# Stick-breaking attention with a pooling branch on eight cores: second multiplies on Pool, spread cache loads, merge weights kept, gate loads four deep

**Profile.** How to read it: one execution, slowest core, us unless ns; L and a number is a source line. 1 busy time by engine, 2 the same in 40 slices (tenths; PEclk the granted TensorE clock), 3 DMA queues, 4 the chain that set the end, 5 groups by cost and what they waited for, 6 DMA issues and landing times.

```text
span 2199.2 us, 33106 instructions; the slowest of 8 cores (2179.4 to 2199.2 us)
## 1 busy us (share of the span) xinstructions
PE 1689.6 (77%) x8524; PEld 766.7 (35%) x8524; DVE 1411.6 (64%) x1627; ACT 924.4 (42%) x1577; POOL 419.2 (19%) x528
## 2 busy tenths in 40 slices
PE   4888987889788978798857766485684577898696
PEld 2433443434333433343423323242242233343242
DVE  3488887989758755532657667475675657762434
ACT  3566765767621122203645546274564540110202
POOL 1311100011025421122311101001101006433030
PEclk9999998999889989899978888798897788999998
DMA  8666878677762179565686878978788773127664
GB/s 210 151 126 144 163 161 147 155 152 145 164 149 48 37 195 270 174 176 172 143 156 110 147 128 155 84 151 158 116 167 113 143 149 87 20 42 178 201 172 148
DMA packets 398240, 313.73 MB, mean 143 GB/s; under 512 B 322416, under 2 KB 322416, under 8 KB 392944
## 3 DMA queue, kind: packets, MB, share of 16 engines
q1 hardware_dynamic: 373632, 214.35, 42.7%
q0 software_dynamic: 24432, 97.27, 24.9%
HBM read 230.75 MB, written 85.38 MB: 144 GB/s over the span
## 4 chain that ended last, share of the span: by engine, by line
PE 36%; DMA 22%; DVE 12%; issue 10%; SPq 7%; ACT 6%; POOL 5%; DVEq 1%; ACTq 0%; POOLq 0%
PE psG L836 9%; DMA AT<-AS 8%; SPq L1364 6%; DVE PS L1106 5%; PE psO L901 5%; DMA gates<-mst 5%; DMA gt<-gates 4%; PE psG L844 4%; POOL S L1304 3%; PE psG L927 3%; PE psG L955 3%; DMA o<-xp 3%; PE psG L827 3%; PE z L860 2%; PE z L927 2%
## 5 line engine op out<-in xcount | busy, mean ns | idle before, releaser
L1106 DVE TENSOR_TENSOR_SCAN PS<-om 128x128 bf16<-128x128 f32 (+7 forms) x260 | 348.9, 1342 | 174.2 <-ACT om L1020 160.0
L836 PE MATMUL psG<-hT,W 128*128 128x512 bf16 (+1 forms) x1728 | 371.1, 361 | 2.9 <-ACT vst L987 1.9
L1020 ACT ACTIVATE om<-z 128x1024 f32<-128x1024 f32 (+7 forms) x404 | 317.8, 787 | 80.6 <-DVE PS L1106 69.3
L860 PE MATMUL z<-kT,qT 128*128 128x512 bf16 (+3 forms) x640 | 184.5, 362 | 215.5 <-ACT AS L1027 201.8
L1106 DVE TENSOR_TENSOR_SCAN PS<-om,PS 128x1024 bf16<-128x1024 f32 x136 | 319.0, 2346 | 36.4 <-ACT om L1020 36.1
L1027 ACT ACTIVATE AS<-z 128x1024 bf16<-128x1024 f32 (+7 forms) x404 | 319.5, 791 | 21.4 <-DMA AT<-AS 21.4
L844 PE MATMUL psG<-hT,W 128*128 128x512 bf16 (+1 forms) x1152 | 271.4, 383 | 3.6 <-DVE GAT L1086 2.8
L1119 DVE TENSOR_TENSOR AS<-AS,PS 128x1024 bf16<-128x1024 bf16 (+7 forms) x404 | 225.9, 560 | 0.4
L836 PEld LDWEIGHTS psG<-hT,W 128*128 128x128 bf16 x1728 | 153.9, 98 | 169.8 <-issue 13.5
L901 PE MATMUL psO<-AT,vtok 128*128 128x512 bf16 (+3 forms) x640 | 144.7, 378 | 85.3 <-DMA AT<-AS 84.1
L1008 ACT ACTIVATE mst<-psG 128x512 f32<-128x512 f32 (+1 forms) x144 | 81.2, 565 | 263.0 <-DMA gates<-mst 157.5
(11 more groups left out here) (117 smaller groups left out, 1977.9 us busy)
## 6 DMA issues: line engine op xcount, KB each, us to landing
gates<-mst SPq DMA_DIRECT2D x128, 256.0 KB, 2.7
gt<-gates SPq DMA_DIRECT2D x64, 512.0 KB, 7.8
xt<-xp SPq DMA_DIRECT2D x32, 512.0 KB, 9.5
v_p<-vst POOLq DMA_DIRECT2D x64, 256.0 KB, 3.9
k_p<-kst SPq DMA_DIRECT2D x64, 256.0 KB, 2.6
W<-w_ab POOLq DMA_DIRECT2D x16, 1024.0 KB, 10.5
o<-xp SPq DMA_DIRECT2D x32, 512.0 KB, 4.6
y_p<-o SPq DMA_DIRECT2D x32, 512.0 KB, 3.0
```

Source lines behind the costliest of these rows:

```text
L836: ins = e.matmul(st.g.bank[:, 0:st.n], lhsT=Wh[st.u.slot][:, kc, j, :], rhs=hT[:, kc, st.t0:st.t0 + st.n], start=kc == 0, stop=kc == KC - 1)
L860: ins = e.matmul(z[:, b0 - p.c0:b1 - p.c0], lhsT=qT[t.h % 2][:, t.i * 128:(t.i + 1) * 128], rhs=kT[t.h % 2][:, b0:b1], start=True, stop=True)
L1020: e.activation(out=om[p.p % 2][:, 0:L], in_=zb[p.p % 2][:, 0:L], func=AF.Sigmoid, scale=-SCALE).then_inc(s_om, 1)
L1106: e.tensor_tensor_scan(out=P_[:, p.c1:p.c0:-1], data0=src_, data1=src_, initial=init, op0=ALU.mult, op1=ALU.bypass).then_inc(s_sc, 1)
```

**Starting point.**

| what | value |
|---|---|
| time, median of 3 runs (lowest to highest) | 2276.31 us (2207.76 to 2282.37) |
| the profiled execution | 2200.77 us |
| its span on the slowest core | 2199.2 us |
| spans of the eight cores | 2179.4 to 2199.2 us |
| mean granted TensorE clock of the cores | 0.904 to 0.910 |
| busy PE / DVE / ACT / Pool | 1689.6 / 1411.6 / 924.4 / 419.2 us |
| the chain that ended last, by engine | PE 36%; DMA 22%; DVE 12%; issue 10%; SPq 7%; ACT 6%; POOL 5% |

**Computes.**

```python
z = jnp.einsum('bqhd,bkhd->bhqk', q, k) * (128 ** -0.5)
mask = kpos[None, :] < qpos[:, None]              # strictly causal
log_beta = jax.nn.log_sigmoid(z)
log_1m = jnp.where(mask, log_beta - z, 0.0)
after = lax.cumsum(log_1m, axis=3, reverse=True) - log_1m
a = jnp.where(mask, jnp.exp(log_beta + after), 0.0)
out = jnp.einsum('bhqk,bkhd->bqhd', a, v)
...
y_a = (att * silu(ga)) @ w_br_a
y_b = (pb * silu(gb)) @ w_br_b
m = sigmoid(mg)[..., :1024] * y_a + sigmoid(mg)[..., 1024:] * y_b
x + m @ w_out                                     # then RMSNorm
```

**Change tried.**

- The multiply of the second piece of each prompt tile of over 1024 keys is emitted on Pool, with a semaphore of its own (`s_mup`). The transposing DMA of the tile and the scan two tiles later wait for both. The multiplies of first pieces, of smaller tiles and of sample tiles stay on DVE.
- The first two cached key loads and first three cached value loads of an odd head's sample tokens were issued together at that head's start; they are issued one at a time, at pieces 4, 8, 12, 16 and 20 of the head before.
- The merge keeps blocks 1, 2 and 3 of the branch weights for the second half of the tokens and loads only block 0 again: five loads per sequence in place of eight.
- The gate buffer `gt` has four slots (three before), `xt` three of its own (a fourth lies over `gt` slot 3 and is used in the first sequence only), and three merge products of side A are started ahead instead of two.
- One of the two U evictions of the pooling stage goes from DVE to ACT.
- The third weight slot's first load is issued after the tenth normed tile instead of at the start; the zeroing of `PS` comes earlier in Pool's order.
- `MUL` and `STORE` are constants; with `STORE = "sp"` the stores stay where they were.

```diff
-    gt = [rb.alloc("gt%d" % i, [128, 2, 512], F32) for i in range(3)]
-    xt = [rb.alloc("xt%d" % i, [128, D], F32) for i in range(4)]
+    gt = [rb.alloc("gt%d" % i, [128, 2, 512], F32) for i in range(4)]
+    xt = [rb.alloc("xt%d" % i, [128, D], F32) for i in range(3)]
+    xt.append(gt[3][:].rearrange("p g t -> p (g t)"))
...
+        def plan_mult(m):
+            m.by = "pool" if MUL == "split" and not m.first and m.t.sample is None else "dve"
+            m.mu = tick("mu_" + m.by)
+            m.t.md, m.t.mp = now("mu_dve"), now("mu_pool")
+            add("mult", p=m)
...
-                caches = [ca for ca in samples if ca.h == h and ca.p.t.s == s]
-                for ca in caches[:2]:
-                    add("ckeys", ca=ca)
-                for ca in caches[:3]:
-                    add("cvalues", ca=ca)
+                soon = [ca for ca in samples if ca.h == h + 1 and ca.p.t.s == s]
+                steps = [("ckeys", 0), ("cvalues", 0), ("ckeys", 1), ("cvalues", 1), ("cvalues", 2)] if soon else []
+                for i, (kind, k) in enumerate(steps):
+                    cache_at[own[4 + 4 * i].p] = (kind, soon[k])
+            if p.p in cache_at:
+                add(cache_at[p.p][0], ca=cache_at[p.p][1])
...
-        gu = [group("dve"), group("dve")]
+        gu = [group("act"), group("dve")]
...
-            for jj in range(4):
+            for jj in (1, 2, 3, 0) if half else (0, 1, 2, 3):
...
-                        own.append(Rec("mg", ..., u=("ab", s, 4 * half + jj), ga=None, gb=None))
+                        own.append(Rec("mg", ..., u=("ab", s, 4 if half and not jj else jj), ga=None, gb=None))
...
-        for m in merges[:3]:
+        for m in merges[:4]:
             add("gload", m=m, av=now("av"), ms=halves("ms"))
...
-    for i in range(3):
+    for i in range(2):
         issue_unit(i, 0)
...
                     if p.first:
                         if t.t > 1:
-                            e.wait_ge(s_mu, tiles[t.t - 2].ps[-1].p + 1)
+                            e.wait_ge(s_mu, tiles[t.t - 2].md)
+                            at_least(e, s_mup, tiles[t.t - 2].mp)
...
+                elif st.kind == "mult" and st.p.by == "pool":
+                    p, t = st.p, st.p.t
+                    a_ = AS[:, t.off + p.c0:t.off + p.c1]
+                    e.wait_ge(s_sg, p.p + 1)
+                    e.wait_ge(s_sc, p.p + 1)
+                    e.tensor_tensor(out=a_, in0=a_, in1=PS[t.t % 2][:, p.c0 + 2:p.c1 + 2], op=ALU.mult).then_inc(s_mup, 1)
...
                 elif st.kind == "T":
                     t = st.t
-                    e.wait_ge(s_mu, t.done)
+                    e.wait_ge(s_mu, t.md)
+                    at_least(e, s_mup, t.mp)
```

More of the change, by code:

```diff
@@ L20 @@
 TRANSPOSE = "dma"
+MUL = "split"
+STORE = "sp"
 class Rec:
@@ L172, in build_nc @@
         units += [("g", s_, 3 - i) for i in range(4)]
-        units += [("ab", s_, i) for i in range(8)]
+        units += [("ab", s_, i) for i in range(5)]
     unit_of = {}
@@ L211, in build_nc @@
     norms = []
+    x_loads = [0, 0, 0, 0]
+    x_prior = [0, 0, 0, 0]
     hT_at = {}
@@ L215, in norm_steps @@
         n = tick("norm") - 1
-        norms.append(Rec("norm", n=n, s=s, src=src, ntok=ntok, tt=tt, zfree=0))
+        slot = n % 4 if s == 0 else n % 3
+        x_loads[slot] += 1
+        norms.append(Rec("norm", n=n, s=s, src=src, ntok=ntok, tt=tt, zfree=0, slot=slot, no=x_loads[slot], prior=x_prior[slot]))
+        x_prior[slot] = n + 1
         hT_at[(s, tt)] = n + 1
@@ L222, in norm_run @@
         k = len(seq_norms)
-        for r in seq_norms[:4]:
+        ahead = 4 if seq_norms[0].s == 0 else 3
+        for r in seq_norms[:ahead]:
             add("xload", r=r)
@@ L227, in norm_run @@
                 add("normA", r=seq_norms[i])
-                if i + 4 < k:
-                    add("xload", r=seq_norms[i + 4])
+                if i + ahead < k:
+                    add("xload", r=seq_norms[i + ahead])
             if 0 < i <= k:
@@ L420, in plan_attention @@
         first = {own[0].p: (own, h) for h, own in enumerate(seq)}
+        cache_at = {}
         due = []
@@ L508, in plan_attention @@
                 m = flat[j - 1]
-                add("mult", p=m)
+                plan_mult(m)
                 if m.final:
-                    m.t.done = m.p + 1
                     if TRANSPOSE == "dma":
@@ L587, in plan_seq @@
                     done = i if i >= 0 else -1
+                    if i == 9:
+                        issue_unit(2, 0)
             v0(done)
@@ L594, in plan_seq @@
             add("vload", s=s, h=h, need=now("av"), no=tick("vl%d" % h), vs=halves("v"))
+        add("pzero", mt=now("mt"), on=now("out"))
         for it in items0:
@@ L621, in plan_seq @@
             own = []
-            for jj in range(4):
+            for jj in (1, 2, 3, 0) if half else (0, 1, 2, 3):
                 for j in (2 * jj, 2 * jj + 1):
                     for (t0, n, samp, fix) in cl[2 * half:2 * half + 2] + (cl[4:] if half else []):
-                        own.append(Rec("mg", m=None, s=s, j=j, t0=t0, n=n, half=half, lt=t0 - half * (T // 2), u=("ab", s, 4 * half + jj), ga=None, gb=None))
+                        own.append(Rec("mg", m=None, s=s, j=j, t0=t0, n=n, half=half, lt=t0 - half * (T // 2), u=("ab", s, 4 if half and not jj else jj), ga=None, gb=None))
             for k, m in enumerate(own):
                 m.m = len(merges) + k
-                m.end = k + 1 == len(own) or own[k + 1].u != m.u
+                m.end = (k + 1 == len(own) or own[k + 1].u != m.u) and (half == 1 or m.u[2] == 0)
             merges += own
@@ L648, in side_b @@
             k = m.m - m_base
[L649 to L652, removed]
+            if k + 4 < len(merges):
+                add("gload", m=merges[k + 4], av=now("av"), ms=halves("ms"))
+        for m in merges[:3]:
+            side_a(m)
         plan_z(pend)
@@ L750, in build_nc @@
         s_mu = sem("s_mu")
+        s_mup = sem("s_mup")
         s_tr = [sem("s_tr%d" % i) for i in range(8)]
@@ L765, in build_nc @@
         s_fix = sem("s_fix")
-        s_gt = [sem("s_gt%d" % i) for i in range(3)]
+        s_gt = [sem("s_gt%d" % i) for i in range(4)]
         s_mt = sem("s_mt")
@@ L880, in tensor @@
                     bank_free(e, st.g)
-                    e.wait_ge(s_mu, st.t.done)
+                    e.wait_ge(s_mu, st.t.md)
                     tb = st.g.bank.bitcast(BF16).rearrange("p (k t) -> p k t", k=8)
@@ L973, in scalar @@
                     n, N = st.r.n, st.r.ntok
-                    x_, h_ = xt[n % 4], hn[n % 2]
-                    e.wait_ge(s_x[n % 4], 16 * (n // 4 + 1))
+                    x_, h_ = xt[st.r.slot], hn[n % 2]
+                    e.wait_ge(s_x[st.r.slot], 16 * st.r.no)
                     if n > 1:
@@ L1008, in scalar @@
                     e.activation(out=mst[st.m % 2][:, 0:st.n], in_=st.g.bank[:, 0:st.n], func=AF.Sigmoid).then_inc(s_ea, 1)
+                elif st.kind == "kstore" and STORE == "act":
+                    k = st.st
+                    e.wait_ge(s_ea, k.g.ev)
+                    if k.small:
+                        e.dma_start(out=k_s[k.h], in_=k.stage[:]).then_inc(s_kss[k.slot], 16)
+                    else:
+                        e.dma_start(out=k_p[k.s, k.h, :, k.t0:k.t0 + 512], in_=k.stage[:]).then_inc(s_ks[k.slot], 16)
+                elif st.kind == "mstore" and STORE == "act":
+                    m = st.st
+                    e.wait_ge(s_ea, m.g.ev)
+                    e.dma_start(out=gates[m.s, m.j, m.side, :, m.t0:m.t0 + m.n], in_=mst[m.m % 2][:, 0:m.n]).then_inc(s_ms[m.m % 2], 16)
                 elif st.kind == "astart":
@@ L1037, in scalar @@
                 elif st.kind == "pool":
+                    e.wait_ge(s_pg, st.gu[0].f + 1)
+                    if st.old is not None:
+                        e.wait_ge(s_wv[0], st.old.w1[0])
+                        at_least(e, s_fix, st.old.f1)
+                        e.wait_ge(s_pool, st.u - 1)
+                    e.activation(out=Ub[st.u % 2][:, 0, 16:16 + st.n], in_=st.gu[0].bank[:, 0:st.n], func=AF.Identity).then_inc(s_ea, 1)
                     for d in range(2):
@@ L1075, in vector @@
                     e.wait_ge(s_gld, 16 * st.r.gl)
-                    e.scalar_tensor_tensor(out=hn[n % 2][0:N, :], in0=xt[n % 4][0:N, :], scalar=rsT[0:N, n:n + 1], in1=g_bc[0:N, :],
+                    e.scalar_tensor_tensor(out=hn[n % 2][0:N, :], in0=xt[st.r.slot][0:N, :], scalar=rsT[0:N, n:n + 1], in1=g_bc[0:N, :],
                                            op0=ALU.mult, op1=ALU.mult).then_inc(s_hn, 1)
@@ L1111, in vector @@
                         e.tensor_copy(out=carry[:, 0:1], in_=P_[:, 1:2]).then_inc(s_cy, 1)
-                elif st.kind == "mult":
+                elif st.kind == "mult" and st.p.by == "dve":
                     p, t = st.p, st.p.t
@@ L1144, in vector @@
                         e.wait_ge(s_pool, u - 1)
-                    for j in range(2):
```

(25 more changed lines are left out.)

**Predicted.** DVE was taken to set the first attention's pace only together with PE, with about 250 us of stalls in the second. Terms 20 + 40 + 30 + 5 = 95 us took 2208 to about 2113 us, set at 2125, range 2055 to 2195.

**After the run.** Faster: a run takes 1.5% less time than it did.

The kernel takes 2173.23 us (median of 4 runs, 2168.53 to 2184.77) where the kernel before took 2242.07 us (2207.76 to 2282.37). The ratio is 0.9854, 95% interval 0.9814 to 0.9894: 1.5% faster, some 32 us of the 2208 us of an undisturbed run. Forecast were 83 us.

What follows compares the result with a forecast made beforehand.

Steps and rivals of the forecast that it cites:

- 20 us in the first attention: First attention: moving 64 multiplies per sequence (44 us) to Pool gains 20 us, since PE is as full as DVE.
- 40 us in the second: Second attention: 30 us from spreading the cache loads plus 10 us for the lighter DVE.
- 30 from cache loads that no longer come in a burst: Second attention: DVE's waits at small tiles and before long scans, laid on the load burst; half counted, 30 us.
- 10 from the lighter DVE: Second attention: 10 us gained because DVE has fewer multiplies.
- 30 us in the two merges: Merges: a fourth slot and three fewer weight loads return 25 us in the last, about 5 us in the first.
- 5 us in the start and the pooling stages: Start and pooling: perhaps 5 us gained together.
- a chance of 0.20: Whole kernel: time within 2% of before, 0.20; faster by over 2% had 0.70, slower by over 2% 0.10.
- it hides behind the next tile's scans: Both attentions: Pool's added multiplies, 2.2 us each, 141 us per attention, fit beside its other work and hide behind scans.
- lateness of Pool's multiply: Attentions: Pool finishes multiplies late, delaying transposes, gate stores and scans 1.5 us at all 128, 195 us, ending about 2310 us.

**Why the prediction was off.**

The forecast was 83 us off the time, by a sum of four terms: 20 us in the first attention from a lighter DVE, 40 us in the second (30 from cache loads that no longer come in a burst, 10 from the lighter DVE), 30 us in the two merges, 5 us in the start and the pooling stages. Measured were some 32 us (ratio 0.9854, 0.9814 to 0.9894). The direction and the time's range held; the size of the change did not. What came, a time within 2% of the one before, had been given a chance of 0.20.

The main cause: moving the second multiplies of the long tiles to Pool cost DVE more than it saved. The step that failed is "it hides behind the next tile's scans". It was taken that two engines side by side cost nothing but their own time. The multiply's own length on Pool had been estimated well (2.2 us; the median is 2.05 us). In the changed kernel a scan of 1024 columns takes up to 3.99 us, against 2.36 us at most before; scans took 150 us more on the slowest core, the multiplies on DVE 88 us less. A dummy multiply on Pool that no engine waits for, with all real multiplies on DVE, lengthened the first attention from 520.0 to 592.2 us; with the dummy's waits alone it was 523.7 us. So it is the company and not a wait. Where the real multiplies are on Pool the first attention has 556.0 us, against 517.0 us before. With only this part of the change made, the kernel was 2% slower (ratio 1.0205, 1.016 to 1.025).

One of the two pays, and in full. Over the eight cores of the changed kernel a scan and a Pool multiply overlap 1098 times. In 855 of these the scan is longer than the shortest of its shape by 0.3 us or more. In the other 243 it isn't, and in 233 of them the multiply ends 1.69 us after the scan: nearly all of the 1.9 us that it takes with nothing of DVE beside it. Who starts first decides in the main. Of the 895 scans that began after the multiply had begun (median 0.35 us after), the median is 1.39 us longer; of the 203 that had begun first, 0.02 us. By the recorded starts the rule isn't exact: 63 of those 203, begun at most 0.58 us ahead, were 1.8 to 2.4 us longer all the same. The Trainium skill, in "SBUF — State Buffer", section "Who interferes with whom", says that a DVE instruction with two inputs in SBUF contends with a Pool instruction that reads SBUF, because its second input comes through the read interface that both share, that the shared ports are an exclusive lock, and that the order of issue decides who blocks. The trace agrees, with the numbers above. Here it falls badly, since the multiply starts as one scan ends, and in 895 of 1098 meetings it was ahead of the next scan. The profile of before had the sign of it, in a milder form: Pool's casts of 512 columns took 607 to 2210 ns,

```profile
L1253 POOL CAST kT<-kst x64: 607/988/2210, 44.4 to 1650.2; 128x512 bf16<-128x512 f32 x64
```

0.61 us where no scan was beside them and 1.10 us, in the mean, where one was. DVE's normalising multiply of 1024 columns had it plainer: 1.28 us alone, and 1.97 to 2.00 us in all 112 cases, over eight cores, in which it started 0.36 us or so behind one of Pool's adds. Where it had started first, the add took 2.17 us in place of 1.27 us (start, duration in us, first merge of before):

```profile
801.15 1.27 DVE L1076 SCALAR_TENSOR_TENSOR hn<-xt,rsT,g_bc 128x1024 bf16<-128x1024 f32 x1
801.38 2.17 POOL L1325 TENSOR_TENSOR MT<-gt 128x512 bf16<-128x512 f32 x1 [14.49 <-DVE gt L1184]
...
807.37 1.27 POOL L1325 TENSOR_TENSOR MT<-gt 128x512 bf16<-128x512 f32 x1 [3.31 <-DVE gt L1184]
807.73 2.00 DVE L1076 SCALAR_TENSOR_TENSOR hn<-xt,rsT,g_bc 128x1024 bf16<-128x1024 f32 x1
```

The strongest way to a loss that the forecast named, lateness of Pool's multiply for transposes, stores and scans, was not the one. Nobody waited for the dummy, and it slowed the scans no less. In the changed kernel, where DVE does wait for the real one, it did so four times on the slowest core, 21.3 us in all (in total, times, longest), where 195 us had been reckoned for lateness:

```profile
DVE PS L1143 <- POOL AS L1306: 21.3, 4, 7.2
```

Term by term:
- "20 us in the first attention" from the lighter DVE came out as 39 us lost. DVE was busy 490 us in it where it was 440 us (mean of eight cores). With the dummy on Pool, taking the second multiplies off DVE was worth 36 us (592.2 to 556.0 us), more than forecast, but the dummy had cost 72 us; both numbers hold the time by which the dummy lengthened DVE's own multiplies (287.5 us in the whole kernel, 222.9 us without it).
- "30 us" for spreading the cache loads failed. It rested on a wait of 62.5 us of DVE for ACT at the small tiles, laid on the burst; that is a cause put to a wait without a run. With DVE multiplies and the loads spread as in the change, the second attention took 728.5 us, 19 us more than before; with the loads in the burst and the rest as in the change, 715.5 us. DVE's wait for ACT ahead of its scans did shrink, from 143.5 to 105.3 us on the slowest core of each, but its wait for PE's products with the values rose, from 69.0 to 116.3 us; in the views of waits of the second attention (us in total, times, longest), before and with the multiplies on DVE:

```profile
DVE PS L1106 <- ACT om L1020: 143.5, 37, 24.8
...
DVE GAT L1126 <- PE psO L901: 69.0, 13, 18.5
```

```profile
DVE GAT L1163 <- PE psO L920: 116.3, 19, 18.3
...
DVE PS L1143 <- ACT om L1050: 105.3, 42, 31.3
```

  The loads were spread in the plan but not in time: Pool reaches a load as soon as nothing in its own queue holds it, 15 us ahead of the piece for the first and the fifth. One wait ahead of each brought 704.5 us, so what spreading could give against the burst was some 11 us and not 30. These stage times are of one profile each, and the cores of a profile lie 15 to 40 us apart in this stage, so differences of some 10 us are rough. The forecast also took the stage for longer than it is: its stretch, 1075 to 1850 us, ran 55 us into the pooling stage.
- That is also why the whole change and the change with all multiplies on DVE take the same time (2173 and 2171 us) though their attentions differ: having the multiplies on Pool cost 36 us in the first attention and returned 34 us in the second. Of the 34 us, 21 came because the waits ahead of Pool's multiply kept Pool's loads to the pace of the scans, shown by a kernel with the waits and no multiply (707.6 us). With the waits in place, moving the multiplies to Pool added 32 us to the first attention (523.7 to 556.0 us) and took 13 us off the second (707.6 to 694.1 us). The dummy splits these 13 us in two: adding it to the waits cost 21 us (to 728.7 us), and dropping DVE's second multiplies then gave 35 us (to 694.1 us), where 10 us had been forecast. That DVE has idle time there for the longer scans to fill (217 us per core before, against 77 us in the first attention) fits the smaller cost; why the relief is worth 35 us in such a stage stays open. PE wasn't quicker: it was busy 497 us with Pool's multiplies and 490 us with DVE's, at granted clocks of 0.87 and 0.85. Nor is it shown why loads 15 us early cost 20 us. They land later than with the waits (10.5 us against 6.8 us for the keys), but in the kernel with the burst they land later still (11.6 us) and its stage is shorter.
- The merges were forecast at 5 and 25 us and brought 15.6 and 17.5 us: the sum, 33 us against 30, was right, the split was not. DVE's wait for gates, 44.9 us at its larger group of the last merge, is 5.3 us, but its wait for PE there rose from 7.4 to 31.8 us. Fourth slot and fewer weight loads were not told apart.
- Start and pooling, forecast at 5 us, brought 5.0, 7.0 and 7.7 us. This term was sized too small by 15 us. With only the multiplies moved to Pool the pooling stages stayed at 155.9 and 173.4 us, so the gain is from the rest of the change; which part of it, the U eviction on ACT or another, was not run alone.

What the change could have had: with DVE multiplies and one wait before each moved load the kernel took 2152.16 us, ratio 0.9713 (0.964 to 0.979), 2.9% faster than before.

**What to carry to other kernels.**

Work moved from DVE to Pool isn't free for DVE: before counting it as relief, look in the trace for DVE instructions that already run beside one of Pool's, compare the longest with the shortest of the same shape on both engines, and ask which of the two will start first. Here it was Pool's in 895 of 1098 meetings, since the end of one scan released it just ahead of the next. An order in a plan is not an order in time: a queue that issues loads runs ahead until something in it waits, so a load that is meant to be spread needs a wait on the work that it is to go with. And when undoing the suspected part leaves the time unchanged, compare stage by stage before calling the part harmless; here 36 us more in one attention and 34 us less in the other stood behind the zero.

**What the runs showed of the hardware.**

- A scan beside a Pool multiply of 1024 bf16 columns: 1.57 us longer in the mean if they share over 1.5 us (648 scans of eight cores); the multiply itself takes between 1.88 and 4.26 us, and 1.89 to 1.93 us in the 34 cases with nothing of DVE beside it.
- Pool's multiply of 1024 bf16 columns has a median of 2.05 us, DVE's in the kernel before a mean of 0.68 us: three times the time on Pool, before the cost to the scan.
- Pool's casts of 512 columns hardly hurt scans, since they mostly start second. In the kernel before, 315 of 334 casts that share over 0.2 us with a scan had started after it, and those scans have the usual length of their shape (median). Of the 19 that had started first, 10 were at most 0.03 us ahead and cost their scan nothing; the other 9 cost it 0.09 to 0.40 us. After the change the casts' median rose from 988 to 1218 ns:

```profile
L1289 POOL CAST kT<-kst x64: 605/1218/2605, 42.1 to 1665.9; 128x512 bf16<-128x512 f32 x64
```
